# One layer of an encoder step: the odd layer as 72 tile steps, with part of its selection counted on ScalarE

**Profile.** The page is one execution under the profiler, slowest core; times in us unless marked ns, Lnnn a source line. Parts: engine busy times, 40 slices in busy tenths (PEclk is TensorE's granted clock), DMA queues, the critical chain, the costliest instruction groups (busy, mean ns, idle before and its releaser), DMA issues.

```text
span 3188.7 us, 47584 instructions
## 1 busy us (share of the span) xinstructions
PE 2968.2 (93%) x17994; PEld 2783.2 (87%) x18097; DVE 1422.7 (45%) x3335; ACT 931.5 (29%) x2279; POOL 772.9 (24%) x403
## 2 busy tenths in 40 slices
PE   7999999989999999999867787999989999999997
PEld 6999999979999999998646565788879999999995
DVE  3666544143222333224498987444562333222224
ACT  3777766131000000002522232444440000000014
POOL 2000002223333333432011111112023333433330
PEclk9999999999999999999876665999999999999998
DMA  5122122201111111110000010110011111111111
GB/s 145 49 80 62 55 59 87 74 28 47 47 46 42 44 46 39 48 51 17 12 19 17 18 31 1 28 29 28 7 32 44 44 46 39 48 51 43 42 33 55
DMA packets 209707, 138.13 MB, mean 43 GB/s; under 512 B 28082, under 2 KB 189554, under 8 KB 209586
## 3 DMA queue, kind: packets, MB, share of 16 engines
q1 hardware_dynamic: 208930, 136.27, 14.4%
q10 hardware_dynamic: 656, 0.26, 0.0%
HBM read 116.77 MB, written 19.71 MB: 43 GB/s over the span
## 4 chain that ended last, share of the span: by engine, by line
PE 79%; DVE 13%; ACT 4%; issue 2%; DMA 0%; POOL 0%; DVEq 0%; ACTq 0%; POOLq 0%
PE ps L1085 22%; PE ps L1087 21%; PE ps L1086 21%; DVE sel_mask L2073 5%; PE ps L1376 3%; PE ps L1197 3%; PE ps L1474 2%; PE ps L1355 1%; DVE Y L2249 1%; PE ps L1109 1%; PE ps L1343 1%; PE ps L1344 1%; DVE yc L2441 1%; DVE Hl L2475 1%; DVE sd L2437 1%
## 5 line engine op out<-in xcount | busy, mean ns | idle before, releaser
L1085 PE MATMUL ps<-Xh,w_hi 128*128 128x352 f32 (+3 forms) x3216 | 1057.6, 329 | 41.7 <-DVE Xl L2446 24.9
L1087 PE MATMUL ps<-Xh,w_lo 128*128 128x352 f32 (+3 forms) x3216 | 1042.7, 324 | 0.0
L1086 PE MATMUL ps<-Xl,w_hi 128*128 128x352 f32 (+3 forms) x3216 | 1042.1, 324 | 0.0
L916 POOL TENSOR_TENSOR w_hi<-w_raw,zero 128x1024 fp32r<-128x1024 f32 x154 | 292.8, 1901 | 1744.8 <-PE ps L1087 1145.7
L1085 PEld LDWEIGHTS ps<-Xh,w_hi 128*128 128x128 f32 (+1 forms) x3216 | 609.8, 190 | 48.3 <-issue 32.1
L1086 PEld LDWEIGHTS ps<-Xl,w_hi 128*128 128x128 f32 (+1 forms) x3216 | 611.0, 190 | 1.0
L1087 PEld LDWEIGHTS ps<-Xh,w_lo 128*128 128x128 f32 (+1 forms) x3216 | 609.3, 189 | 0.5
L2473 DVE TENSOR_TENSOR hid_f<-ps,gate_s 128x352 f32<-128x352 f32 x132 | 69.2, 524 | 770.6 <-PE ps L1087 770.6
L918 POOL TENSOR_TENSOR w_lo<-w_raw,w_hi 128x1024 fp32r<-128x1024 f32 x154 | 375.0, 2435 | 12.1
L1085 PE MATMUL ps<-Hh,w_hi 128*128 128x352 f32 x1056 | 343.5, 325 | 9.7 <-DVE Hl L2475 9.7
L1087 PE MATMUL ps<-Hh,w_lo 128*128 128x352 f32 x1056 | 341.2, 323 | 0.0
(11 more groups left out here) (231 smaller groups left out, 3667.3 us busy)
## 6 DMA issues: line engine op xcount, KB each, us to landing
w_raw<-in_w_ffn_in_dram SPq DMA_DIRECT2D x176, 256.0 KB, 3.1
w_raw<-in_w_ffn_out_dram SPq DMA_DIRECT2D x88, 256.0 KB, 2.8
w_raw<-in_w_in_even_dram SPq DMA_DIRECT2D x48, 256.0 KB, 3.3
w_raw<-in_w_in_odd_dram SPq DMA_DIRECT2D x26, 256.0 KB, 3.5
x_in<-in_x_prompt_dram SPq DMA_DIRECT2D x8, 512.0 KB, 9.1
w_raw<-in_w_out_even_dram SPq DMA_DIRECT2D x16, 256.0 KB, 3.2
w_raw<-in_w_out_odd_dram SPq DMA_DIRECT2D x16, 256.0 KB, 3.2
out_dram<-Y SPq DMA_DIRECT2D x8, 512.0 KB, 2.7
```

Of the source, the lines that this page charges most:

```text
L916: pool.tensor_tensor(view(WH[w][:, :]), raw, zeros, ALU.add).then_inc(S["w_split"], 1)
L1085: pe.matmul(out, wh, hi, start=first, stop=False)
L1086: pe.matmul(out, wh, lo, start=False, stop=False)
L1087: return pe.matmul(out, wl, hi, start=False, stop=last)
```

**Timings so far.**

- timed runs: 3184.92, 3189.05, 3191.52 us (median 3189.05)
- profiled execution, its span: 3188.7 us
- TensorE matmul busy: 2968.2 us (93%)
- VectorE busy: 1422.7 us (45%)
- ScalarE busy: 931.5 us (29%)
- GpSimd busy: 772.9 us (24%)
- chain that ended last: TensorE 79%, VectorE 13% (5% the selection counts, line 2073), ScalarE 4%

**Task.**

```python
score = jnp.einsum('bqh,bqhk->bqk', w_idx.astype(jnp.float32) * (H_IDX ** -0.5), jax.nn.relu(dots))
score = jnp.where(chunk_visible(q_pos, k_pos), score, NEG)
_, sel = lax.top_k(score, n_sel)          # 256 of the keys for the prompt
...
mix = jnp.concatenate([oc.reshape(b, t, C_W), od.reshape(b, t, D_W)], -1)
return jnp.einsum('btn,nd->btd', mix, w_out), new_c, new_d, dki
```

**Patch.**

- The stages of the C and D blocks become one loop of 72 steps (8 blocks of 9 tiles). In step n TensorE does the scores of tile n and then the transposes and value products of tile n-1. Projections of later blocks are placed in fixed steps, half a job before the transposes and half after; keys, values and D's queries go through a staging buffer in SBUF.
- The output of a block is transposed, split and parked in DRAM; at the end all parked blocks are loaded into `Xh` and `Xl`, and one output projection of 24 jobs sums over all eight blocks in PSUM. GpSimd makes the residual.
- Every C step takes one bit of the selection (steps 0 to 31); steps 32 to 35 take the masks, two tiles a step. The counts of `ACT_TILES` (by the diff tiles 6, 7 and 8: 896, 1024 and 544 columns) are sums of signs on ScalarE; the other four tiles (2304 columns) stay on VectorE. ScalarE's tiles get some more VectorE work before their masks.
- Maxima give the negated maximum at once, and barriers ahead of C and D go away. Index scores are interleaved with six projection jobs.

```diff
+OD_KINDS = "CCCCDDDD"
+OD_LAST = len(OD_KINDS) - 1
+OD_STEPS = TILES * len(OD_KINDS)
+OD_UNITS = [("K", 0), ("C", 0), ("C", 1), ("K", 1), ("C", 2), ("KD", 0), ("C", 3), ("D", 0), ("D", 1), ("D", 2), ("D", 3)]
+OD_HEAD = [(0, 0), (0, 1), (1, 0), (1, 1), (1, 2), (0, 2)]
+OD_JOBS = OD_HEAD + [(u, c) for u in range(2, len(OD_UNITS)) for c in range(3)]
+OD_P = {job: p for p, job in enumerate(OD_JOBS)}
+OD_JOB_STEPS = {2: (6, 7, 8), 3: (10, 11, 12), 4: (15, 16, 17), 5: (19, 20, 21), 6: (24, 25, 26), 7: (28, 30, 32),
+                8: (42, 43, 44), 9: (51, 52, 53), 10: (60, 61, 62)}
+OD_JOB_AT = {n: OD_P[u, c] for u, steps in OD_JOB_STEPS.items() for c, n in enumerate(steps)}
+OD_STAGED = [p for p, (u, c) in enumerate(OD_JOBS) if OD_UNITS[u][0] != "C"]
+OD_SPLIT = [p for p in OD_STAGED if OD_UNITS[OD_JOBS[p][0]][0] != "K"]
+OD_PART = dict(units=len(OD_UNITS) + KB, jobs=len(OD_JOBS) + 3 * KB)
+OD_QUERIES = [OD_UNITS.index((kind, OD_KINDS[:g].count(kind))) for g, kind in enumerate(OD_KINDS)]
...
-SELECT_AHEAD = {True: 6, False: 2}
...
+ACT_TILES = [t for t in INDEX_TILES if t >= NT - 2]
+DVE_TILES = [t for t in INDEX_TILES if t not in ACT_TILES]
+TINY, HUGE = 2.0 ** -126, 3.0e38
+def most_below(t):
+    nk = tile_spec("D", t)[3]
+    return float(nk - 2 * N_SEL[t] if t in ACT_TILES else nk - N_SEL[t])
+def select_parts(n):
+    return [n] if n < BITS else range(*{BITS + k: (BITS + 2 * k, min(BITS + 2 * k + 2, SELECT_PARTS)) for k in range(4)}.get(n, (0, 0)))
...
+                def park_output(g, k):
+                    sem, n = o_evicted(("o", g, k))
+                    sp.wait_ge(sem, n)
+                    cols = slice(k * 4 * P, min((k + 1) * 4 * P, T))
+                    for half, buf in enumerate(o_output(g, k)):
+                        sp.dma_start(o_park[g, half, :, cols], buf.bitcast(F32)).then_inc(S["o_ost"], 16)
...
+                sp.wait_ge(S["o_ost"], 16 * 6 * OD_LAST)
+                for g in range(OD_LAST):
+                    sp.wait_ge(S["o_res"], 2 + g)
+                    for half, buf in enumerate((Xh, Xl)):
+                        sp.dma_start(buf[:, g, :].bitcast(F32), o_park[g, half]).then_inc(S["o_old"], 16)
+                for u in range(OD_LAST + 8, len(OD_UNITS) + KB):
+                    load_unit(od, u)
...
+                def residual(k):
+                    pool.tensor_tensor(Y[:, k, :], Xh[:, k, :].bitcast(F32), Xl[:, k, :].bitcast(F32), ALU.add).then_inc(S["o_res"], 1)
...
+                for k in [OD_LAST, *range(OD_LAST)]:
+                    residual(k)
+                for u in range(13, len(OD_UNITS) + KB):
+                    split(u)
...
+                for n in range(N_IDX):
+                    index_scores(n)
+                    if n < len(OD_HEAD):
+                        job(n, range(KB))
+                pe.wait_ge(S["relu"], d0("relu", 4 * N_IDX))
+                for c in range(3):
+                    row_transposes(0, c)
+                cache_transposes(0)
+                for n in range(OD_STEPS + 1):
+                    groups = len(od_blocks(n - 1)) if n else 0
+                    if n < OD_STEPS:
+                        score(n, 0)
+                        score(n, 1)
+                    if n in OD_JOB_AT:
+                        job(OD_JOB_AT[n], range(0, KB // 2))
+                    for k in range(min(2, groups)):
+                        prob_transposes(n - 1, k)
+                    if n in OD_JOB_AT:
+                        job(OD_JOB_AT[n], range(KB // 2, KB))
+                    side(n)
+                    for k in range(2, groups):
+                        prob_transposes(n - 1, k)
+                    for k in range(groups):
+                        values(n - 1, k)
+                for k in (1, 2):
+                    output_transposes(OD_LAST, k)
+                pe.wait_ge(S["o_old"], 32 * OD_LAST)
+                for k in range(3):
+                    sem, n = o_evicted(("o", OD_LAST, k))
+                    pe.wait_ge(sem, n)
+                for o in range(3 * KB):
+                    u = len(OD_UNITS) + o // 3
+                    if o % 3 == 0:
+                        ready(od, u)
+                    if o >= 5:
+                        pe.wait_ge(S["o_y"], o - 4)
+                    c = o % 3
+                    for k in range(KB):
+                        mm = three(ps[:, EV_OUT_BANKS[o % 5], 0:CH], o_unit_slot(u), k, Xh[:, k, c * CH:(c + 1) * CH],
+                                   Xl[:, k, c * CH:(c + 1) * CH], k == 0, k == KB - 1)
+                    mm.then_inc(S["d_done"], 1)
...
+            def count_below(part):
+                if part >= BITS:
+                    return
+                act.wait_ge(S["trial"], part + 1)
+                for t in ACT_TILES:
+                    n = INDEX_TILES.index(t)
+                    nq, _, _, nk, _, _ = tile_spec("D", t)
+                    cols = slice(MASK_AT[t], MASK_AT[t] + nk)
+                    act.activation(sel_mask[0:nq, cols], acc_s[0:nq, cols], ACT.Sign, bias=trial[0:nq, n:n + 1].bitcast(F32), scale=-1.0,
+                                   accum_out=n_found[0:nq, n:n + 1]).then_inc(S["counted"], 1)
...
+                for n in range(N_IDX):
+                    index_relu(n)
+                    if n < len(OD_HEAD) - 1:
+                        job_copy(n)
+                        job_high(n)
+                act.wait_ge(S["acc"], d0("acc", 4 * N_IDX))
+                act.wait_ge(S["stores"], d0("stores", 32))
+                token_rows(0, 0)
+                token_rows(0, 1)
+                job_copy(len(OD_HEAD) - 1)
+                job_high(len(OD_HEAD) - 1)
+                token_rows(0, 2)
+                cache_keys(0)
+                for n in range(OD_STEPS + 1):
+                    groups = len(od_blocks(n - 1)) if n else 0
+                    for k in range(min(2, groups)):
+                        prob_rows(n - 1, k)
+                    if n < OD_STEPS:
+                        exps(n)
+                    if n in OD_JOB_AT:
+                        job_copy(OD_JOB_AT[n])
+                    side(n)
+                    for k in range(2, groups):
+                        prob_rows(n - 1, k)
+                    if n in OD_JOB_AT:
+                        job_high(OD_JOB_AT[n])
+                    if n:
+                        output_rows(n - 1)
+                    for part in select_parts(n):
+                        count_below(part)
+                for k in (1, 2):
+                    output_high(OD_LAST, k)
...
                 if part == 0:
                     step(dve.memset(threshold[:, :], -1))
-                    step(dve.memset(trial[:, :], 0))
                     step(dve.memset(n_found[:, :], 0.0))
                     for n, t in enumerate(INDEX_TILES):
                         step(dve.memset(n_sel[:, n:n + 1], float(N_SEL[t])))
+                        step(dve.memset(n_most[:, n:n + 1], most_below(t)))
                     settle()
-                elif part < BITS:
-                    step(dve.tensor_scalar(trial[:, :], threshold[:, :], 1 << (BITS - 1 - part), None, ALU.bitwise_xor))
+                    dve.memset(trial[:, :], 0).then_inc(S["trial"], 1)
+                elif part <= BITS:
+                    dve.wait_ge(S["counted"], len(ACT_TILES) * part)
+                    step(dve.tensor_tensor(enough[:, :], n_found[:, :], n_most[:, :], ALU.is_le))
                     settle()
+                    step(dve.copy_predicated(threshold[:, :], enough[:, :], trial[:, :]))
+                    settle()
+                    if part < BITS:
+                        dve.tensor_scalar(trial[:, :], threshold[:, :], 1 << (BITS - 1 - part), None, ALU.bitwise_xor).then_inc(S["trial"], 1)
                 if part < BITS:
-                    for n, t in enumerate(INDEX_TILES):
+                    dve.wait_ge(S["trial"], part + 1)
+                    for t in DVE_TILES:
+                        n = INDEX_TILES.index(t)
                         nq, _, _, nk, _, _ = tile_spec("D", t)
                         cols = slice(MASK_AT[t], MASK_AT[t] + nk)
                         step(dve.tensor_scalar(sel_mask[0:nq, cols], acc_s[0:nq, cols], trial[0:nq, n:n + 1].bitcast(F32),
-                                               None, ALU.is_ge, ALU.add, accum_out=n_found[0:nq, n:n + 1]))
-                    settle()
-                    step(dve.tensor_tensor(enough[:, :], n_found[:, :], n_sel[:, :], ALU.is_ge))
-                    settle()
-                    step(dve.copy_predicated(threshold[:, :], enough[:, :], trial[:, :]))
+                                               None, ALU.is_lt, ALU.add, accum_out=n_found[0:nq, n:n + 1]))
                     settle()
                     return
                 n = part - BITS
...
+                if t in ACT_TILES:
+                    small = normal[0:nq, n:n + 1]
```

(238 more changed lines are left out.)

1084 lines of the change are left out of this document (429 added, 655 removed).

**Estimate beforehand.** The prediction took VectorE to bound C, TensorE and per-head turnarounds D; 10 + 240 + 60 + 188 + 96 = 594 us against 719 gave 3064 us, rounded to 3070 us, range 3030 to 3130 us.

**Effect.** New time over old: 0.9734, so faster.

| | before | after |
|---|---|---|
| median of the timed runs | 3187.2 us (four runs) | 3102.31 us (four runs, 3100.11 to 3108.03) |
| ratio to before, 95% interval | | 0.9734 [0.972, 0.9748] |
| span of the profiled execution | 3188.7 us | 3098.3 us |
| VectorE busy | 1422.7 us | 1242.0 us |
| ScalarE busy | 931.5 us | 1017.6 us |

The account below looks back on a forecast made before the run.

Parts of the forecast that it names:

- VectorE bounds C: Odd layer's C heads before the change: VectorE, busy 34 of 40 us, sets the time while the selection runs.
- A step of a C head, put at 7.5 us: C after the change: each of 32 steps takes 7.5 us with waits and projections at partly half clock, 240 us.
- 6.7 us of ScalarE: ScalarE's work in a C step: 2.8 us of signs and some 4 us of other work.
- VectorE's 5 us a step: VectorE's work in a C step: some 2.9 us of counts, about 5 us with maxima and bookkeeping.
- The slow outcome that the prediction feared: C steps: both engines' counts in a closed loop, projections at half clock, 12 us a step, near 3210 us; slower 0.06.
- The start, put at 10 us: Start of the odd layer's C part, from the old kernel's first selection count: adds 10 us.
- The masks, put at 60 us: After the C steps: the masks of seven tiles, all on VectorE, add 60 us.
- A D head at 47 us: D heads: without eviction-bound output block and turnaround, 71.5 us a head falls to 47 us, 188 us together.
- The output projection, put at 96 us: End of the odd layer: 24 jobs of 3.8 us and a short wait for the parked outputs, 96 us.
- The sum: First selection count to next normalization's mean matmuls: 594 us against 719, 125 us less.

**Why the prediction was right, and where its terms were off.**

**Main cause.** The kernel is 85 us faster mainly because VectorE, which bound the selection of the odd layer, has three of the seven counts of every bit less to do; ScalarE, which before was busy 87 of the 303 us of the selection, counts them as sums of signs. With the loop of 72 steps kept and all seven counts given back to VectorE, the kernel took 3164.7 us, ratio 0.9919: 59 of the 85 us hang on the offload, 26 us on the loop. The profile shows the same: the 31 intervals between threshold updates, one for each bit, took 294.0 us before, 286.3 us in the loop with all counts on VectorE and 214.6 us with four. In the steps in which VectorE neither waits nor has other work, a bit takes 7.88 us with seven counts on VectorE, 6.00 with five and 4.93 with four, and those 4.93 us do not change when the sign counts are left out.

**"VectorE bounds C": right in the main.** VectorE was busy 273 of 303 us while the bits ran. In the old stages, with the three counts simply left out and nobody making them, the kernel took 3139.45 us, ratio 0.984: 51 us, although this frees about 94 us of VectorE (2.95 us a bit). So the old stages had other limits beside VectorE, and the two parts of the change together brought more than the offload could have brought alone. How the 85 us divide depends on the order: 26 for the loop and then 59 for the offload, or at most 51 for the offload and then 34 or more for the loop.

**A step of a C head, put at 7.5 us: too long by 0.6 us.** The bits took 219 us instead of the 240 forecast. The 7.5 us were 6.7 us of ScalarE (2.8 of signs, 4 of other work) and waits on top. ScalarE was busy 191 us in 32 bits, 6.0 us a step. Its signs were sized rightly from the exponential's row (1139 ns for 1024 columns of signs, 1141 ns for the exponential); its other work was not 4 us but about 3.1 (100 us in 202 us with the sign counts left out). VectorE's 5 us a step came out as 5.3 (170 us in 32 bits).

ScalarE is not the only limit, though. With the sign counts left out altogether the kernel took 3084.4 us, only 20 us less than with them. Seven of thirty steps run at VectorE's 4.93 us; with 6.0 us of its own work a step ScalarE cannot keep to that for long. The mean is raised to 6.9 us by steps in which VectorE waits for the sign counts (8.5 us in all), and above all by those in which finished outputs are transposed (6.5 to 11.6 us), where it waits for ScalarE's copy (30 us in all). With that second wait moved behind the counts the kernel took 3092.3 us, ratio 0.9694: 13 us came back, the rest turned into waits for the sign counts and for scores. No single engine binds the bits any more. The slow outcome that the prediction feared, the counts of the two engines one after the other at 12 us a step, did not come: the step took 6.9 us.

**The start, put at 10 us: it took 26 us.** The first count starts at 1628.2 us instead of 1601.9. Six projection jobs, 144 matmuls, and their copies now stand between the index scores, ahead of the first bit; the old kernel ran as many from 1602 to 1640 us, during its first bits.

**The masks, put at 60 us: 58 us.** Rightly sized, and all on VectorE: 55.6 of 58 us busy.

**A D head at 47 us: the step that failed.** The forecast expected a D head (one block of two heads over nine tiles) to fall from 71.5 to 47 us because its output block is no longer bound by evictions and the turnaround goes away. It fell to 59.2 us, and the last head has no projections. All four took 232 us instead of 188. The 12.3 us that a head lost are nearly the output products that moved away: the projection at the end takes 93 us, 11.6 us for each of the eight blocks. TensorE was already full in the old head, and it is full in the new one. Busy time of one D head in the kernel before (start and end, length, then TensorE, its weight loads, VectorE, ScalarE, GpSimd, and TensorE's granted clock):

```profile
2143.40:2214.93 71.53, 68.15 (x478) 59.99 (x492) 33.66 (x119) 33.30 (x92) 11.83 (x7) 1.00 0.07 18
```

And in the kernel after:

```profile
2007.90:2067.00 59.10, 56.60 (x405) 49.10 (x411) 19.49 (x81) 34.02 (x90) 7.74 (x6) 1.00 0.10 33
```

TensorE was busy 68.2 of 71.5 us before and 56.6 of 59.1 us after, both at a granted clock of 1.00, with 73 matmuls fewer; the moved products are 72. That left 3.4 us for another order of the work to take out, and 2.5 us now. The error was to read the evictions of the old output block as time on the path, without adding up what TensorE itself needed in a head; 71.5 us less the moved 11.6 would have given 59.9.

**The output projection, put at 96 us: 93 us.** TensorE is busy 91.8 of 93 us, so the reload of the parked outputs holds it up by about 1 us at most.

**The sum.** Forecast 10 + 240 + 60 + 188 + 96 = 594 us from the first count of the old kernel to the next normalization; measured 26 + 219 + 58 + 232 + 93 = 628 us, against 719 before. D was put 44 us too short and the start 16, the bits 21 us too long; the rest of the sum held.

**What stays open.** The 26 us of the loop were located (behind the bits the layer takes 372.9 us in the loop with all counts on VectorE, 417.1 us before, while the first bit comes 27 us later), but no run took apart the turnarounds and the barriers in it. Nor do the runs show what took up the other half of the freed VectorE time in the old stages.

**What to carry to other kernels.**

Before a merged loop is credited with a gain, add up what the fullest engine needs in one period of the old code: where TensorE is at full clock for all of it, moved work comes back elsewhere, here at 11.6 us a head. Work taken from the engine that binds a stretch pays: 94 us of counts taken from VectorE brought 59 us. Work taken from the one that merely looks busiest pays less: ScalarE was busy 191 of 219 us afterwards, and leaving out some 93 us of its sign counts brought 20 us. Shares of busy time did not tell the two apart; the length of the shortest steps did. After such a move several waits share the stretch, and taking out the longest one returned 13 of 30 us.

**What the runs showed of the hardware.**

Tiny VectorE instructions can take as long as a GpSimd instruction that runs beside them. In the changed kernel the comparison of counts (two operands in SBUF) has a shortest, median and longest time of

```profile
L2093 DVE TENSOR_TENSOR enough<-n_found,n_most x32: 132/157/2319, 1632.4 to 1846.9; 128x7 int32<-128x7 f32 x32
```

The two timelines around its longest, VectorE's and then GpSimd's (start us, length us):

```profile
1703.71 2.32 DVE L2093 TENSOR_TENSOR enough<-n_found,n_most 128x7 int32<-128x7 f32 x1
```

```profile
1703.66 2.35 POOL L1000 TENSOR_TENSOR w_lo<-w_raw,w_hi 128x1024 fp32r<-128x1024 f32 x1
```

VectorE's ends at 1706.03 us, 0.02 us after GpSimd's at 1706.01. The Trainium skill, page "SBUF — State Buffer", section "SBUF: two separate sides", calls the port pair that VectorE and GpSimd share an exclusive lock: between a GpSimd instruction that reads SBUF and a VectorE instruction with two SBUF inputs, whichever starts first keeps it for the whole instruction, and the other fully blocks. This trace agrees with it: GpSimd's instruction began 0.05 us earlier, and VectorE's took 2.32 us.

Other tiny instructions were stretched too. In the kernel before, a trial value made from the thresholds, its only tensor operand (128x7, median 171 ns), took 2.26 us from 1610.02 us, beside a GpSimd instruction from 1609.83 to 1612.24 us. With two tiles on ScalarE, one threshold update (median 171 ns) took 1.80 us from 1711.13 us, beside a GpSimd instruction from 1711.02 to 1712.91 us. It happens in the bits, where VectorE is on the path; no run here measured what it costs in all.

The sign sums and the exponentials alternate on ScalarE in every bit step, and the groups of the bit stretch hold one load of a function table in 219 us. It starts at 1626.92 us, ahead of the first sign sum, so the two functions do not evict each other:

```profile
L1967 ACT ACT_TABLE_LOAD x1 | 1.3, 1283 | 0.0
```
